# One matmul for the decay exponents of a chunk in a Mamba-2 and Conformer layer on eight cores

## The edit

The running sums are split into three bf16 parts, transposed once by TensorE and written to DRAM (`cumd`). For each unit, four DMAs put them in rows of `LH` and `RH`, whose other rows are constants made once on GpSimd. Chunk exponents are then one matmul over 46 rows: 12 + 3 rows give the difference of the two sums, 31 rows add the mask in steps of four tokens. The exponential covers the 512 columns in place in PSUM; the product takes the minimum with one first (`cbm` holds the exact mask). A bank is free for the next `seg` when the product has read it.

```diff
             def seg(u, c):
-                g, s = divmod(u, 4)
-                if 4 * u + c >= 2:
-                    e.wait_ge(*act_done["E", 4 * u + c - 2])
-                e.matmul(v3(ps[5 + c % 2], 4), lhsT=identb, rhs=negm.unsqueeze(1).broadcast_to([128, 4, 128]), start=True, stop=False)
-                for h in range(4):
-                    col = slice(4 * g + h, 4 * g + h + 1)
-                    for t in (dth, dtl):
-                        ins = e.matmul(ps[5 + c % 2][:, h * 128:(h + 1) * 128], lhsT=t[:, 4 * s + c, col].broadcast_to([128, 128]), rhs=trib,
-                                       start=False, stop=(h == 3 and t is dtl))
-                ins.then_inc(*pe_done.up("seg", 4 * u + c))
+                n = 4 * u + c
+                if n >= 2:
+                    e.wait_ge(*dve_done["MT", n - 2])
+                if c == 0:
+                    e.wait_ge(*row_in[u % 2][u])
+                r = rows46(u)
+                e.matmul(ps[5 + c % 2], lhsT=LH[r, 128 * c:128 * c + 128], rhs=RH[r, 512 * c:512 * c + 512], start=True, stop=True).then_inc(
+                    *pe_done.up("seg", n))
...
             def decay(u, c):
                 n = 4 * u + c
                 e.wait_ge(*pe_done["seg", n])
-                if n >= 2:
-                    e.wait_ge(*dve_done["MT", n - 2])
-                g, s = divmod(u, 4)
-                for h in range(4):
-                    ins = e.activation(out=Et[c % 2][:, h, :], in_=ps[5 + c % 2][:, h * 128:(h + 1) * 128], func=AF.Exp,
-                                       bias=ncum[:, 4 * s + c, 4 * g + h:4 * g + h + 1])
-                ins.then_inc(*act_done.up("E", n))
+                e.activation(out=ps[5 + c % 2], in_=ps[5 + c % 2], func=AF.Exp).then_inc(*act_done.up("E", n))
...
             def mt(u, c):
...
-                e.tensor_tensor(out=MT[c % 2], in0=Et[c % 2], in1=cbm[:, c:c + 1, :].broadcast_to([128, 4, 128]), op=ALU.mult).then_inc(
-                    *dve_done.up("MT", n))
+                e.scalar_tensor_tensor(out=MT[c % 2], in0=v3(ps[5 + c % 2], 4), scalar=1.0, in1=cbm[:, c:c + 1, :].broadcast_to([128, 4, 128]),
+                                       op0=ALU.min, op1=ALU.mult).then_inc(*dve_done.up("MT", n))
...
+            def ct(r):
...
+                for p in ((0, 1), (2,))[r]:
+                    for b in range(4):
+                        a = 512 * (p % 2) + 128 * b
+                        ins = e.transpose(psb(7)[:, a:a + 128], cpt[:, p, 128 * b:128 * b + 128], identb)
+                ins.then_inc(*pe_done.up("ct", r))
...
+            for p in range(3):
+                e.dma_start(out=cumd[p].rearrange("(b u) r q -> (u r) b q", b=4), in_=cst[:, p]).then_inc(*cum_out.up(p))
...
+            def load_rows(u):
+                if u >= 2:
+                    e.wait_ge(*pe_done["seg", 4 * (u - 2) + 3])
+                a = 64 * (u % 2)
+                for p in range(3):
+                    e.dma_start(out=v3(LH[a + 4 * p:a + 4 * p + 4, :], 4), in_=cumd[p, u].rearrange("(c h) q -> h c q", c=4)).then_inc(
+                        *row_in[u % 2].up(u))
+                e.dma_start(out=RH[a + 12:a + 15, :], in_=cumd[:, u].rearrange("p r q -> p (r q)")).then_inc(*row_in[u % 2].up(u))
...
+                    if s == 3 and 1 <= n < 31:
+                        load_rows(n + 1)
```

More of the change, by code:

```diff
@@ L102, in build_pass @@
     kf = din("kf", [128, K_N])
-    kb = din("kb", [128, 1408])
+    kb = din("kb", [128, 1540])
     w_dt = din("w_dt", [128, 8, 32])
@@ L129, in build_pass @@
     ynd = nc.dram_tensor("ynd", [128, 16, SEQ], BF16, kind="Internal").ap()
+    cumd = nc.dram_tensor("cumd", [3, 32, 16, 128], BF16, kind="Internal").ap()
     ud = nc.dram_tensor("ud", [2, 4, 32, 82, 128], BF16, kind="Internal").ap()
@@ L148, in build_pass @@
     KF = sb("KF", [128, K_N], F32, r0)
-    KB = sb("KB", [128, 1408], BF16, r0)
+    KB = sb("KB", [128, 1540], BF16, r0)
     identb, trib, bmk = KB[:, 0:128], KB[:, 128:256], s16(KB[:, 256:1280])
-    negm = KB[:, 1280:1408]
+    rh0, lh0, hind = KB[:, 1280:1408], KB[:, 1408:1536], KB[:, 1536:1540]
     dth = sb("dth", [128, 16, 32], BF16, r0)
@@ L198, in build_pass @@
     usp = sb("usp", [128, 512], F32, pa1)
-    dtav = sb("dtav", [128, 16, 32], F32, list(pa1))
+    pa3 = list(pa1)
+    dtav = sb("dtav", [128, 16, 32], F32, pa3)
+    cpt = sb("cpt", [128, 3, 512], BF16, pa3)
+    cst = sb("cst", [128, 3, 4, 128], BF16, pa3)
     xn = sb("xn", [128, 4, 1024], BF16, pa1)
@@ L203, in build_pass @@
     xns = sb("xns", [64, 1024], BF16, pa1)
-    assert pa1[0] <= x0 + 164 * 512
+    assert pa1[0] <= x0 + 164 * 512 and pa3[0] <= pa1[0]
     U4 = sb("U4", [128, 82, 128], BF16, [v0])
@@ L226, in build_pass @@
     cbm = sb("cbm", [128, 4, 128], F32, pb)
-    Et = [sb("Et%d" % i, [128, 4, 128], F32, pb) for i in range(2)]
+    RH = sb("RH", [128, 2048], BF16, pb)
+    LH = sb("LH", [128, 512], BF16, pb)
     MT = [sb("MT%d" % i, [128, 4, 128], BF16, pb) for i in range(2)]
@@ L287, in build_pass @@
     h0f_in, h0T_in, hs_out, yn_out = ring("h0f_in", 2), ring("h0T_in", 2), ring("hs_out", 2), ring("yn_out", 2)
+    cum_out, row_in = tally("cum_out", 16), ring("row_in", 2)
     ht_out, raw_out = ring("ht_out", 2), tally("raw_out", 16)
@@ L291, in build_pass, with rows46 @@
     xo_in, y_out = ring("xo_in", 4), ring("y_out", 4)
+    def rows46(u):
+        return slice(64 * (u % 2), 64 * (u % 2) + 46)
     SRC = {"wg": w_wg, "c1": w_c1, "c2": w_c2, "wo": w_wo}
@@ L310, in build_pass @@
     for j in range(8):
-        ORDER += [("vg", 19 + j), ("tp", 2 * j), ("tp", 2 * j + 1)]
+        ORDER += [("vg", 19 + j), ("tp", 2 * j), ("tp", 2 * j + 1)] + ([("ct", j)] if j < 2 else [])
     ORDER += [("vg", 27 + j) for j in range(7)] + [("gt", j) for j in range(6)]
@@ L473, in cums @@
                 e.matmul(ps[6][0:64, 64:96], lhsT=samem, rhs=dta_s, start=True, stop=True).then_inc(*pe_done.up("cq"))
+            def ct(r):
+                if r == 0:
+                    e.wait_ge(*dve_done["cpt"])
+                    e.wait_ge(*act_done["ec"])
+                else:
+                    e.wait_ge(*act_done["cst", 0])
+                for p in ((0, 1), (2,))[r]:
[3 more added lines that the diff above has]
+                ins.then_inc(*pe_done.up("ct", r))
             def toep(z):
@@ L560, in _ @@
                     cums()
+                elif kind == "ct":
+                    ct(n)
                 elif kind == "tp":
@@ L890, in _ @@
                     e.activation(out=dend_s, in_=dend_s, func=AF.Exp).then_inc(*act_done.up("dend_s"))
+                elif kind == "ct":
+                    e.wait_ge(*pe_done["ct", n])
+                    w = (1024, 512)[n]
+                    e.activation(out=cst.rearrange("p a b q -> p (a b q)")[:, 1024 * n:1024 * n + w], in_=psb(7)[:, 0:w], func=AF.Copy).then_inc(
+                        *act_done.up("cst", n))
                 elif kind == "tp":
@@ L1137, in conv_out @@
                 if n == 22:
+                    e.wait_ge(*cum_out.total())
                     for t in up_out:
@@ L1211, in _ @@
                     e.tensor_tensor(out=dend_s, in0=ps[6][0:64, 64:96], in1=dtm_s, op=ALU.subtract).then_inc(*dve_done.up("dendd"))
+                    cp, ig = [cpt[:, p].rearrange("p (g i h) -> p i g h", g=8, i=16) for p in range(3)], lambda t: t.rearrange("p i (g h) -> p i g h", g=8)
+                    e.tensor_copy(out=cp[0], in_=ig(ncum)).then_inc(*dve_done.up("cp", 0))
+                    e.wait_ge(*dve_done["cp", 0])
+                    e.tensor_tensor(out=ig(dtav), in0=ig(ncum), in1=cp[0], op=ALU.subtract).then_inc(*dve_done.up("cr", 0))
+                    e.wait_ge(*dve_done["cr", 0])
+                    e.tensor_copy(out=cp[1], in_=ig(dtav)).then_inc(*dve_done.up("cp", 1))
+                    e.wait_ge(*dve_done["cp", 1])
+                    e.tensor_tensor(out=cp[2], in0=ig(dtav), in1=cp[1], op=ALU.subtract).then_inc(*dve_done.up("cpt"))
                 elif kind == "tp":
@@ L1584, in _ @@
             taps4(0)
+            e.tensor_copy(out=v3(LH, 4), in_=lh0.unsqueeze(1).broadcast_to([128, 4, 128]))
+            for c in range(4):
+                ins = e.tensor_tensor(out=v3(RH[:, 512 * c:512 * c + 512], 4), in0=hind.unsqueeze(2).broadcast_to([128, 4, 128]),
+                                      in1=rh0.unsqueeze(1).broadcast_to([128, 4, 128]), op=ALU.add)
+            ins.then_inc(*pool_done.up("rows"))
             e.dma_start(out=hist_s.rearrange("p a b c -> p (a b c)"), in_=st_xT[0]).then_inc(*hist_in.up(0))
@@ L1719, in _ @@
             read_u(0, 2)
-            for n in range(17, 30):
+            for n in range(17, 22):
+                write_u(n)
+            e.wait_ge(*act_done["cst", 1])
+            for p in range(3):
+                e.dma_start(out=cumd[p].rearrange("(b u) r q -> (u r) b q", b=4), in_=cst[:, p]).then_inc(*cum_out.up(p))
+            for n in range(22, 30):
                 write_u(n)
@@ L1742, in store_h @@
```

(12 more changed lines are left out.)

## What the kernel has to compute

```python
cum = jnp.cumsum(dtc * a.reshape(g, r), axis=2)            # in chunks of 128 tokens
seg = cum[:, :, :, None] - cum[:, :, None]
decay = jnp.exp(jnp.where(mask, seg, -jnp.inf))            # mask: lower triangle, 128 x 128
cb = jnp.einsum('bcqgn,bckgn->bcqkg', cc, bc)
y_intra = jnp.einsum('bcqkgr,bckgrp->bcqgrp', cb[..., None] * decay, xdt)
...
st = jnp.einsum('bcqgn,bcqgrp->bcgrpn', bc, xdt * decay_end[..., None])
y_inter = jnp.einsum('bcqgn,bcgrpn->bcqgrp', cc, h_starts) * jnp.exp(cum)[..., None]
y = y_intra + y_inter
```

## The kernel as it stood

| What | Before |
|---|---|
| median of 3 runs, us | 1766.88 |
| profiled execution: own time, span, us | 1764.15, 1762.6 |
| TensorE / DVE / ACT / POOL busy, us | 1436.9 / 876.9 / 824.8 / 580.7 |
| chain that ended last: PE / ACT / issue / DVE / DMA | 57% / 12% / 11% / 10% / 5% |
| stretch 824 to 932 us (four units): PE / DVE / ACT / POOL busy, us | 90.59 / 71.32 / 69.85 / 51.92 |
| granted TensorE clock in that stretch, share of 2.4 GHz | 0.97 |
| `L620` matmuls, from the first to the last start, us | 479.2 to 1343.8 |
| `L616` matmul 128x512, mean ns of one, in 700 to 1450 us | 386 |
| `L916` ACTIVATE 128x512 out of PSUM, mean ns of one | 618 |

### One profiled run, no edit

How to read it: one execution, slowest core, us unless ns; L and a number is a source line. 1 busy time by engine, 2 the same in 40 slices (tenths; PEclk the granted TensorE clock), 3 DMA queues, 4 the chain that set the end, 5 groups by cost and what they waited for, 6 DMA issues and landing times.

```text
span 1762.6 us, 31435 instructions; the slowest of 8 cores (1750.1 to 1762.6 us)
## 1 busy us (share of the span) xinstructions
PE 1436.9 (82%) x9616; PEld 742.4 (42%) x9616; DVE 876.9 (50%) x1539; ACT 824.8 (47%) x1842; POOL 580.7 (33%) x589
## 2 busy tenths in 40 slices
PE   3756978686897987879888888789785999999976
PEld 1322444444553444444444444344342444444432
DVE  1232257666367566665766657666676111111135
ACT  0323342545766766666656666566564111111133
POOL 1000131500245354453645535454354000222235
PEclk8887999996799999999999999999997999999988
DMA  9565524311104225142251332513222622222246
GB/s 248 161 118 143 137 49 103 87 37 37 38 12 114 61 62 117 24 102 73 53 124 25 94 82 50 112 35 79 78 49 75 222 37 48 67 37 37 42 136 234
DMA packets 121834, 151.57 MB, mean 86 GB/s; under 512 B 25774, under 2 KB 101806, under 8 KB 117546
## 3 DMA queue, kind: packets, MB, share of 16 engines
q1 hardware_dynamic: 108714, 103.52, 18.7%
q0 software_dynamic: 12960, 46.04, 15.8%
HBM read 154.90 MB, written 43.56 MB: 113 GB/s over the span
## 4 chain that ended last, share of the span: by engine, by line
PE 57%; ACT 12%; issue 11%; DVE 10%; DMA 5%; POOL 2%; DVEq 0%; SPq 0%; ACTq 0%; POOLq 0%
PE ps L587 11%; PE ps L752 10%; PE ps L754 6%; PE ps L454 6%; PE ps L583 4%; DMA wa<-w_ada 4%; PE ps L784 3%; ACT Et L935 3%; DVE yg L1276 2%; PE ps L411 2%; PE ps L510 2%; ACT L935 2%; PE ps L620 2%; ACT sil L852 2%; ACT sq L955 1%
## 5 line engine op out<-in xcount | busy, mean ns | idle before, releaser
L587 PE MATMUL ps<-hT,rb 128*128 128x512 bf16 x1536 | 377.3, 391 | 23.6 <-DVE cb_s L1306 15.6
L587 PEld LDWEIGHTS ps<-hT,rb 128*128 128x128 bf16 x1536 | 142.7, 100 | 184.0 <-issue 52.4
L1251 DVE TENSOR_TENSOR MT<-Et,cbm 128x512 bf16<-128x512 f32 x128 | 165.5, 1298 | 81.6 <-ACT Et L935 77.0
L935 ACT ACTIVATE Et<-ps,dt_all 128x128 f32<-128x128 f32 x512 | 146.1, 375 | 38.9 <-DVE MT L1251 23.6
L1050 ACT ACTIVATE sgc<-ps 128x512 f32<-128x512 f32 (+1 forms) x80 | 40.9, 522 | 257.8 <-PE ps L754 257.0
L583 PE MATMUL ps<-xpad,Dg 128*128 128x512 bf16 x512 | 126.2, 386 | 23.8 <-ACT xact L921 18.7
L1510 POOL TENSOR_TENSOR Hd<-HT,dt_all 128x256 f32<-128x256 f32 x128 | 83.9, 655 | 160.6 <-DVE HT L1263 153.9
L454 PE MATMUL ps<-wv,hT 128*128 128x512 bf16 (+1 forms) x544 | 128.4, 398 | 2.4 <-DVE ust L1118 2.4
L1259 DVE TENSOR_TENSOR ytmp<-ps,dt_all 128x256 f32<-128x256 f32 x128 | 54.0, 422 | 150.2 <-PE ps L638 142.0
L754 PE MATMUL ps<-hT,rb 128*128 128x512 bf16 (+1 forms) x640 | 128.1, 343 | 0.0
L1611 POOL TENSOR_TENSOR xdtd<-xdt,dt_all 128x1024 bf16<-128x1024 bf16 x32 | 60.8, 1900 | 195.2 <-DVE xdt L1379 195.2
(11 more groups left out here) (242 smaller groups left out, 2807.0 us busy)
## 6 DMA issues: line engine op xcount, KB each, us to landing
h0f<-st_h SPq DMA_DIRECT2D x64, 256.0 KB, 3.4
o_hs<-h0f SPq DMA_DIRECT2D x64, 256.0 KB, 2.8
wa<-w_ada SPq DMA_DIRECT2D x12, 1024.0 KB, 11.8
rb<-w_wg POOLq DMA_DIRECT2D x8, 1536.0 KB, 10.9
xt<-xp SPq DMA_DIRECT2D x16, 512.0 KB, 12.4
h0T<-st_hT POOLq DMA_DIRECT2D x32, 256.0 KB, 4.3
ynd<-ynst SPq DMA_DIRECT2D x32, 256.0 KB, 2.1
yn<-ynd SPq DMA_DIRECT2D x4, 2048.0 KB, 19.9
```

The source lines that it names most:

```text
L587: ins = e.matmul(bank, lhsT=w[:, kc, c0_:c0_ + 128], rhs=hT[:, kc, blk(s)], start=(kc == 0), stop=(kc == 7))
L935: ins = e.activation(out=Et[c % 2][:, h, :], in_=ps[5 + c % 2][:, h * 128:(h + 1) * 128], func=AF.Exp, bias=ncum[:, 4 * s + c, 4 * g + h:4 ...
L1251: e.tensor_tensor(out=MT[c % 2], in0=Et[c % 2], in1=cbm[:, c:c + 1, :].broadcast_to([128, 4, 128]), op=ALU.mult).then_inc(*dve_done.up("MT ...
```

## Measured

The kernel now needs 0.76% less time.

| What | Before | After |
|---|---|---|
| fast-run ratio after / before, 95% interval | | 0.9924 (0.9908 to 0.9941) |
| median of all four runs, us | | 1753.57 |
| profiled execution: own time, span, us | 1764.15, 1762.6 | 1752.29, 1750.7 |
| PE / DVE / ACT busy, us | 1436.9 / 876.9 / 824.8 | 1392.3 / 827.9 / 762.1 |
| Mamba stage, median of 8 cores, us | 863.7 | 842.15 |

The kernel is faster by 0.8%, about 13 us, where 40 us were forecast. Runs in which the cores of one die were in a slower state are left out of the ratios; that leaves 1751.89, 1752.29 and 1754.86 us after, and 1765.28 and 1766.88 us before. "Stage" is from here on the time between the starts of the first and the last exponent matmul; it is read from the profiled execution of each kernel on all eight cores. It is 21.5 us shorter.

The account below looks back on a forecast made before the run. The prediction took TensorE's in-order queue, busy about 85% of the Mamba stage, as the limit. 57 - 19 - 4 + 6 gave about 40 us less: 1729 us, range 1702 to 1753.

Parts of the forecast that it names:

- a chunk saves about 0.45 us: TensorE's queue, Mamba stage: one 512-column matmul (0.22 us) replaces a chunk's 0.67 us; 128 chunks save 57 us.
- bank wait: TensorE waits for a PSUM bank now released by the product: near 0.9 us in 32 units, net 18 to 20 us lost.
- the forecast's own sum: Whole kernel: 57 saved, 19 lost to bank wait, 4 to preparation, 6 gained from shorter stalls: about 40 us less.
- I count that as slack: ScalarE's exponentials and VectorE's product get shorter; counted only as 5 to 10 us of shorter stalls.
- The long stall: 6 us in every fourth unit, ending with VectorE's state update; an earlier queue may wait longer there, so gain can vanish.
- the clock: Slower side: bank waits reach 2 us or more and TensorE's clock falls in pauses, about 1775 us; slower by over 2%: 0.04.
- The durations of the new exponential: ScalarE: four exponentials of 375 ns become one of some 0.65 us; VectorE's product goes from 1.30 to about 0.70 us.
- The 4 us for the preparation: Convolution stage: added copies, transposes and row writes cost perhaps 4 us.

## Review

### Why the prediction was wrong

**The main cause, stated outright.** The change made the kernel 0.8% faster, about 13 us, where 40 us were forecast. Its Mamba stage (first to last exponent matmul, median of the eight cores) became 21.5 us shorter. The one matmul for nine freed TensorE's queue as planned, but the queue spent nearly all of it on other waits: with nine matmuls a chunk put back and everything else left as changed, the stage took 844.75 us, against 842.15 changed and 863.7 before. On core 7 the one matmul made TensorE busy for 34.5 us less and idle for 32.9 us more. The other 19 us of the stage came without it, from the shorter work of ScalarE and VectorE. Some 2.5 to 5 us were lost again ahead of the stage, in its preparation.

The split depends on the order in which the parts are put in. The old kernel with only the four exponentials made one took 856.7 us; the kernel with only the product taken out of PSUM (bank released by it, and the preparation) took 857.85 us. A kernel with one matmul, one exponential and the product still out of SBUF took 845.45 us, so at that place the matmul is worth up to 11 us (part of it is a shorter exponential and product), and the product's move to PSUM behind it only 3.3 us. One matmul alone in the old kernel was not tried. At neither place does it bring more than a quarter of the 49 us that it takes off the queue. The kernels of this paragraph with nine matmuls a chunk, and the one with nine put back above, leave out the exponent's per-row term; they are read for their time.

**The step that failed** is the first one: "a chunk saves about 0.45 us, and 128 chunks save 57 us, all on the queue that sets the pace". Its size was somewhat off. A chunk went from 0.67 us to 0.27 to 0.30 us, about 0.38 us or 49 us in all. Where a matmul of 46 rows is followed by one of 128 the next start comes 0.08 us later, and with 128 rows in the exponent matmul the stage was 6.05 us shorter. But with 49 us and the measured 24 us of added bank wait the forecast's own sum still gives 27 us. The word "pace" is what failed. TensorE's queue was busy 85% of the stage, and what it is freed of it spends waiting at other places: of the 49 us, set against nine matmuls, 14 us went into projection matmuls that ran slower (below), 32.9 us into idle time, and about 2 us were left (core 7). Its busy share did not show that. Its idle 129 us of 864 (core 7, before) pointed to it, since nearly every wait in them ends on VectorE, ScalarE or GpSimd, and a queue that arrives there earlier can wait longer.

**"I count that as slack"** (the shorter work of the other two engines, with 5 to 10 us of shorter stalls) is the second failed step, in the opposite direction: 19 us. ScalarE went from four exponentials of 375 ns a chunk to one of 584 ns, VectorE's product from 1296 to 684 ns. Their work stands in chains that TensorE waits for: at a unit's start table load 1.28 us, exponential, product, then the matmuls that need it, and behind them on VectorE the sample group's state update. The chain is read from the traces; which link brings how much was not isolated further.

**The bank wait was sized well and still misread.** Forecast: 0.9 us in each of 32 units; measured 33.2 us in 32 waits, 1.04 us each. But taking it away by moving the third chunk behind the projection item made the stage only 7.3 us shorter: 14.7 us of it came back on ScalarE's logarithm, which frees the bank of the next item, and 5.5 us on a step of the sample group (`cb_s`). With the logarithm then put ahead of the exponential, another 6.5 us came. In that order the stage took 828.35 us. Of the wait that was taken away, less than a quarter was time.

**The long stall and the clock.** The prediction feared that the 6 us stall on the state update would swallow gains. It swallowed 13.3 us of the one matmul's (32.7 us with nine matmuls, 46.0 us with one). The same stall was also there, at 6.0 us, in the old kernel, behind another stretched operation. VectorE of core 7 in the old kernel (start and duration in us, line, operation, idle before):

```profile
1007.05 5.05 DVE L1251 TENSOR_TENSOR MT<-Et,cbm 128x512 bf16<-128x512 f32 x1 [1.60 <-ACT Et L935]
```

and GpSimd in the same stretch:

```profile
1005.45 4.06 POOL L1491 TENSOR_TENSOR Dg<-KB,KF 128x512 bf16<-128x512 bf16 x4
1009.46 0.11 POOL L1499 MEMSET xpad<- 128x12 bf16 x1
1009.52 2.02 POOL L1529 TENSOR_TENSOR h0f<-h0f,cdc 128x512 f32<-128x512 f32 x2
```

A product that takes 0.67 us at best took 5.05 us and ended at 1012.1, just after GpSimd's run of work ended at 1011.5. After the change the product reads PSUM and took 671 to 693 ns in all 128 cases on that core (673 to 5054 ns before); the same stretch of GpSimd work now hits the next VectorE operation with two SBUF operands, `ynst`, two of them in 5.33 us:

```profile
1001.05 5.33 DVE L1320 SCALAR_TENSOR_TENSOR ynst<-yg,KF,rstd 128x512 bf16<-128x512 f32 x2
```

beside GpSimd's

```profile
998.65 4.06 POOL L1523 TENSOR_TENSOR Dg<-KB,KF 128x512 bf16<-128x512 bf16 x4
1002.66 0.11 POOL L1531 MEMSET xpad<- 128x12 bf16 x1
1002.72 2.02 POOL L1561 TENSOR_TENSOR h0f<-h0f,cdc 128x512 f32<-128x512 f32 x2
1004.71 1.11 POOL L1542 TENSOR_TENSOR Hd<-HT,dt_all 128x256 f32<-128x256 f32 x1
```

So part of what the product gained was handed to `ynst` (mean 1004 to 1318 ns) and the state update behind it came as late as before. The Trainium skill, "SBUF — State Buffer", section "SBUF: two separate sides", states that VectorE with two SBUF inputs and a GpSimd operation that reads SBUF take a shared port pair from each other for whole instructions. These traces agree in that VectorE's operation with two SBUF inputs is stretched and the product with a PSUM operand never is. They differ from it in the length: in both places shown VectorE's operation ends only behind a run of several GpSimd operations, not behind one. That the stall vanishes without this GpSimd work was not tried.

TensorE's granted clock in the stage went from 0.97 to 0.95 on core 7, and was 0.98 with nine matmuls put back. The stall on the state update and the eight 512-column matmuls behind it, in the old kernel:

```profile
1016.99 0.27 PE L699 MATMUL ps<-sq_s,onesb 128*128 128x64 bf16 x2 [6.02 <-DVE h0f L1334]
1017.12 3.57 PE L587 MATMUL ps<-hT,rb 128*128 128x512 bf16 x8
```

in the changed kernel:

```profile
1008.54 0.26 PE L723 MATMUL ps<-sq_s,onesb 128*128 128x64 bf16 x2 [5.96 <-DVE h0f L1366]
1008.67 3.57 PE L613 MATMUL ps<-hT,rb 128*128 128x512 bf16 x8
```

and with nine matmuls put back:

```profile
1008.49 0.22 PE L728 MATMUL ps<-sq_s,onesb 128*128 128x64 bf16 x2 [4.26 <-DVE h0f L1371]
1008.61 2.66 PE L613 MATMUL ps<-hT,rb 128*128 128x512 bf16 x8
```

The eight take 3.57 us, the 1.2 GHz level, after stalls of 6 us, where they take 1.89 us elsewhere. Over the stage the projection matmuls are busy 375.0 us in the changed kernel, 365.1 us in the old one and 361.1 us with nine matmuls put back: 14 us of the shortened queue went into this (core 7; the medians of the cores differ by about as much).

**What was right.** The durations of the new exponential (forecast 0.65 us, measured 0.58) and of the product (0.70, measured 0.68), and the fear that the long stall keeps its length. The 4 us for the preparation have the right size by luck: they were meant for the copies, transposes and row writes, of which no cost could be told from the spread of the cores. What was measured is one wait of TensorE, 4.6 us, on GpSimd, which fills the constant rows first, a work that the forecast did not list; with the rows filled later the time from the last value matmul to the stage was 5 us shorter (175.85 us for 180.8, both with the third chunk moved), as long as in the old kernel (176.1).

**Still open**: why the shorter exponential and the product out of PSUM together are worth 6 us more than one by one. One reason can be read off but was not isolated: with four exponentials the longer chain falls into the bank wait (30.0 us, for 18.0 with one). Open too is what the one matmul brings by itself in the old kernel.

### What to carry to other kernels

Before a cut in the busiest engine's work is booked in full, look at what ends that engine's idle time in the same stretch: where nearly all of it ends on other engines' chains, as here with 129 us of 864, an earlier arrival can turn into longer waits, here 32.9 of 34.5 us. Price the parts of a change on the other engines too, however much slack their busy share shows, when they stand in the chain those waits end on. When a wait is removed, the next one in line gives the gain its size: here 30 us of wait bought 7 us, and the next 13 us bought 6.5.

### What the runs showed of the hardware

- A matmul of 46 rows and 512 columns takes as long as one of 128 rows (median 377 and 379 ns), but the next matmul with 128 rows started 0.30 us after it instead of 0.22 us. The Trainium skill, "TensorE: Matmul & The Clock Gate", section "LDWEIGHTS (loading the stationary operand)", has the time of the weight load independent of the number of rows. The traces agree nearly (median 93 ns with 46 rows, 96 ns with 128); of the spacing behind a change of row count that section says nothing.
- An exponential of 512 columns in place in PSUM took 584 ns, from PSUM to a bf16 tile in SBUF 593 ns; from PSUM to a float32 tile in SBUF with a per-partition bias it took 685 ns, and four of 128 columns in place with that bias took 350 ns each.
- VectorE's product of 128x512 took 670 to 693 ns with one operand in PSUM and 673 to 6489 ns with both in SBUF (core 7 of all kernels); the longest, 5054 ns in the old kernel and 6489 ns in the old kernel with one exponential, stand beside a run of GpSimd's work.
- After 6 us without a matmul, eight matmuls of 512 columns took 3.57 us instead of 1.89 us; after 4.26 us, 2.66 us.
